# Two-block transformer forward: the first norm's weight and the forgetting heads laid out by features

**Profiler page.** One profiled execution on the slowest core, in us unless ns is written; L12 is line 12 of the kernel. 1 busy time (PEld: TensorE's weight loads), 2 busy tenths in 40 slices (PEclk: granted clock), 3 DMA queues, 4 the chain that ended last, 5 costly groups with the idle time before them and its releaser, 6 DMA issues.

```text
span 2359.8 us, 33769 instructions
## 1 busy us (share of the span) xinstructions
PE 2349.6 (100%) x13228; PEld 2026.4 (86%) x13228; DVE 1539.9 (65%) x1397; ACT 1200.6 (51%) x1205; POOL 71.3 (3%) x48
## 2 busy tenths in 40 slices
PE   9999999999999999999999999999999999999999
PEld 7889899888888898888888888888888888888887
DVE  5666865566666787556667666467667667467666
ACT  5446664544544485445445445655445445555444
POOL 0000410000000023000000000000000000000000
PEclk9999999999999999999999999999999999999999
DMA  8655544466565563446566556546565556644653
GB/s 280 192 192 179 161 132 164 153 195 194 174 207 187 174 196 126 143 152 202 190 195 214 192 187 196 182 143 191 193 193 190 190 184 196 187 161 155 211 181 121
DMA packets 328777, 427.96 MB, mean 181 GB/s; under 512 B 15521, under 2 KB 294177, under 8 KB 328434
## 3 DMA queue, kind: packets, MB, share of 16 engines
q1 hardware_dynamic: 324688, 412.47, 54.9%
q10 hardware_dynamic: 3970, 14.17, 1.7%
q0 software_dynamic: 32, 0.07, 0.0%
HBM read 425.60 MB, written 1.05 MB: 181 GB/s over the span
## 4 chain that ended last, share of the span: by engine, by line
PE 95%; DVE 2%; ACT 2%; issue 1%; POOL 0%; ACTq 0%; DVEq 0%
PE ps L1054 25%; PE ps L983 17%; PE ps L984 17%; PE ps L985 17%; PE ps L1058 13%; PE ps L996 2%; PE ps L1229 1%; DVE wlo L1568 1%; ACT whi L499 0%; ACT arena L513 0%; PE ps L1384 0%; PE ps L1362 0%; PE ps L968 0%; PE ps L1293 0%; DVE xn L1835 0%
## 5 line engine op out<-in xcount | busy, mean ns | idle before, releaser
L1568 DVE TENSOR_TENSOR wlo<-raw,whi 128x2048 fp32r<-128x2048 f32 x390 | 896.2, 2299 | 520.7 <-ACT whi L499 520.4
L499 ACT ACTIVATE whi<-raw 128x2048 fp32r<-128x2048 f32 x392 | 746.7, 1905 | 572.4 <-PE ps L985 345.3
L1054 PE MATMUL ps<-hT,whi 128*128 128x512 f32 x2560 | 610.7, 390 | 0.0
L1054 PEld LDWEIGHTS ps<-hT,whi 128*128 128x128 f32 x2560 | 474.9, 188 | 95.0
L983 PE MATMUL ps<-whi,hT 128*128 128x512 f32 x926 | 373.5, 403 | 0.6 <-DVE hT L2026 0.3
L985 PE MATMUL ps<-whi,hT 128*128 128x512 f32 x926 | 362.0, 391 | 0.0
L984 PE MATMUL ps<-wlo,hT 128*128 128x512 f32 x926 | 361.4, 390 | 0.0
L1058 PEld LDWEIGHTS ps<-hT,wlo 128*128 128x128 f32 x2560 | 329.3, 191 | 13.1
L1058 PE MATMUL ps<-hT,wlo 128*128 128x256 f32 x2560 | 333.3, 283 | 0.0
L983 PE MATMUL ps<-whi,aT_hi 128*128 128x512 f32 x640 | 250.0, 391 | 0.0
L984 PE MATMUL ps<-wlo,aT_hi 128*128 128x512 f32 x640 | 249.9, 391 | 0.0
(11 more groups left out here) (285 smaller groups left out, 1967.4 us busy)
## 6 DMA issues: line engine op xcount, KB each, us to landing
raw<-in_w_ffn SPq DMA_DIRECT2D x264, 512.0 KB, 4.4
raw<-in_w_in SPq DMA_DIRECT2D x144, 512.0 KB, 4.8
raw<-in_ffn_w_down SPq DMA_DIRECT2D x88, 512.0 KB, 4.3
raw<-in_ffn_w_up SPq DMA_DIRECT2D x86, 512.0 KB, 4.0
raw<-in_ffn_w_gate SPq DMA_DIRECT2D x86, 512.0 KB, 4.9
raw<-in_w_out SPq DMA_DIRECT2D x32, 512.0 KB, 4.4
gain<-in_gains ACTq DMA_DIRECT2D x16, 512.0 KB
raw<-in_cross_wk SPq DMA_DIRECT2D x16, 512.0 KB, 4.2
```

Of the source, the lines that this page charges most:

```text
L499: act.activation(whi[:, s, :, 0:cols], raw[:, s, :, 0:cols], ACT.Copy).then_inc(hi_ready, 1)
L1054: pe.matmul(ps[:, G + n, :], whi[:, s, k, n * P:(n + 1) * P], both[k], start=first and k == 0, stop=False, skip_group_check=True)
L1568: dve.tensor_tensor(wlo[:, s, :, 0:cols], raw[:, s, :, 0:cols], whi[:, s, :, 0:cols].bitcast(F32), ALU.subtract).then_inc(lo_ready, 1)
```

**Starting point.**

- time, median of 3 (lowest to highest): 2362.13 us (2357.01 to 2362.51)
- time of the profiled execution: 2362.36 us
- its span: 2359.8 us
- TensorE busy (matmuls): 2349.6 us, 100%
- VectorE busy: 1539.9 us, 65%
- ScalarE busy: 1200.6 us, 51%
- chain that ended last, TensorE's share: 95%
- VectorE, mean of one weight subtraction, 128x2048 (L1568): 2299 ns
- HBM read: 425.60 MB, 181 GB/s over the span

**Task.**

```python
for l in range(DEPTH):                       # DEPTH = 2, D_FF = 2816
    x = x + 0.5 * swiglu(rms_norm(x, ffn1_norm[l]), w_gate[l], w_up[l], w_down[l])
    x = x + hybrid_mixer(rms_norm(x, mix_norm[l]), w_in[l], lb_all[l], ...)
    x = x + memory_cross_attention(rms_norm(x, cross_norm[l]), rms_norm(mem, mem_norm[l]), ...)
    x = x + 0.5 * swiglu(rms_norm(x, ffn2_norm[l]), ...)
return rms_norm(x, final_norm)

# forgetting attention, 8 heads of 64, in the mixer
c = jnp.cumsum(logf, axis=-1)
s = jnp.einsum('bhqd,bhkd->bhqk', q_blk, k) * dh ** -0.5
s = s + (c_blk[..., :, None] - c[:, :, None, :])
s = jnp.where(kpos[None, :] <= qpos[:, None], s, -jnp.inf)
p = jax.nn.softmax(s, axis=-1)
o = jnp.einsum('bhqk,bhkd->bhqd', p, v)
...
return jnp.concatenate([o_h, o_f], axis=-1) @ w_out
```

**Change tried.** The weight of the first norm is loaded as 8 rows of 128, turned by one small transpose and kept as one number per partition; the raw input is turned first and the weight applied to the turned piece, on VectorE. The loads of the input, the identity and the weight stand on other queues and in another order, the filler products at the start are divided otherwise, and the first unit's products have an order of their own. In the forgetting heads the probabilities are scaled by the inverse sums before they are turned (a new step on VectorE, `fox_norm`), and the product takes the values as the stationary side, two heads at a time on the two halves of the output's partitions; the output has features on partitions, is split straight from PSUM, and its two pieces are not turned any more. The negated maximum is made by the reduction itself. Three orders on VectorE change: one `split_lo` ahead of the loop of `zf`, the splits around the forgetting heads, and one `head_lo` ahead of a `cross_norm`.

```diff
-BUSY = (9, 3)
+BUSY = (8, 1, 2)
 S_A, S_B = 5, 2
-V_A, V_B = 29, (12, 10)
+V_A, V_B = 28, (12, 10)
...
-                            if k:
-                                xt = x[0].rearrange("(t p) d -> p t d", p=P)
-                                for i in range(TB, PIECES):
-                                    sp.dma_start(piece(xres, i), piece(xt, i)).then_inc(x_loaded[i], 16)
+                            xt = x[0].rearrange("(t p) d -> p t d", p=P)
+                            for i in ((0,), (2, 3))[k]:
+                                sp.dma_start(piece(xres, i), piece(xt, i)).then_inc(x_loaded[i], 16)
...
-            act.dma_start(gain[0:1, :], gains[0:1, :]).then_inc(gain_loaded, 16)
-            xt = x[0].rearrange("(t p) d -> p t d", p=P)
-            for i in range(TB):
-                act.dma_start(piece(xres, i), piece(xt, i)).then_inc(x_loaded[i], 16)
+            act.dma_start(ident[:, :], eye).then_inc(ident_loaded, 16)
+            act.dma_start(gain[0:KT, 0:P], gains[0:1, :].rearrange("o (k p) -> (o k) p", p=P)).then_inc(gain_loaded, 16)
+            act.dma_start(piece(xres, 1), piece(x[0].rearrange("(t p) d -> p t d", p=P), 1)).then_inc(x_loaded[1], 16)
...
-                    turn_out(T, (0,))
+                    def rounded(i):
+                        h, t = divmod(i, 2)
+                        act.wait_ge(xn_ready, i + 1)
+                        act.activation(hT_hi[:, t, 4 * h:4 * h + 4, :], piece(xn, i).rearrange("p (k c) -> p k c", k=4), ACT.Copy).then_inc(turn_hi, 1)
+
+                    rounded(1)
                     first_split_hi(0, 1)
-                    turn_out(T, (1,))
+                    rounded(2)
                     first_split_hi(1, 0)
-                    turn_out(T, (2,))
+                    rounded(3)
...
-                    if h >= 2:
-                        act.wait_ge(a_out, l * X_HEADS + h - 1)
+                    if h // 2 == 2:
+                        act.wait_ge(turned, PIECES * T3 + 1)
+                    elif h >= 2:
+                        act.wait_ge(a_out, 2 * l + h // 4 + 1)
                     act.activation(fp_t[h % 2], ps[:, G + 1, 0:384], ACT.Copy).then_inc(a_pT, 1)
...
-                turn_out(T3, (0, 1))
+                for i in (0, 1):
+                    act.wait_ge(turned, PIECES * T3 + 3 + i)
+                    act.activation(hT_hi[:, i, 0:4, :], ps[:, TR + i, :].rearrange("p (k c) -> p k c", k=4), ACT.Copy).then_inc(turn_hi, 1)
...
-                turn_out(T3, (2, 3))
+                for i in (0, 1):
+                    act.wait_ge(turned, PIECES * T3 + 1 + i)
+                    act.activation(hT_hi[:, :, 4 + 2 * i:6 + 2 * i, :], ps[:, ACC + 2 + i, :].rearrange("p (k t c) -> p t k c", k=2, t=TB),
+                                   ACT.Copy).then_inc(turn_hi, 1)
...
-            pe.wait_ge(first_ones, 2)
-            def spread_gain(n):
-
-                pe.matmul(ps[:, GAIN_BANKS[n], :], ones_row, gain[0:1, n * 512:(n + 1) * 512], start=True, stop=True).then_inc(first_gain, 1)
-
+            pe.wait_ge(first_ones, 1)
             keep_busy(BUSY[0])
+            pe.wait_ge(ident_loaded, 16)
             pe.wait_ge(gain_loaded, 16)
-            spread_gain(0)
-            keep_busy(BUSY[1])
-            pe.wait_ge(ident_loaded, 16)
+            pe.transpose(ps[:, GAIN_BANK, 0:KT], gain[0:KT, 0:P], ident[0:KT, 0:KT]).then_inc(first_gain, 1)
...
+            def first_turn(i):
+
+                h, t = divmod(i, 2)
+                pe.wait_ge(x_loaded[i], 16)
+                if h:
+                    pe.wait_ge(xn_ready, i - 1)
+                for k in range(4):
+                    mm = pe.transpose(ps[:, TR + t, k * P:(k + 1) * P], piece(xres, i)[:, k * P:(k + 1) * P], ident[:, :])
+                mm.then_inc(turned, 1)
+
+            def first_tokens(banks):
+
+                pe.wait_ge(turn_hi, 1)
+                pe.wait_ge(first_hi, 1)
+                for k in range(2):
+                    pe.matmul(ps[:, banks[0], :], hT_hi[:, 0, k, :], whi[:, 0, k, :], start=k == 0, stop=False, skip_group_check=True)
+                pe.wait_ge(turn_lo, 1)
+                for k in range(2):
+                    pe.matmul(ps[:, banks[0], :], hT_lo[:, 0, k, :], whi[:, 0, k, :], start=False, stop=False, skip_group_check=True)
+                pe.wait_ge(first_lo, 1)
+                for k in range(2):
+                    pe.matmul(ps[:, banks[0], :], hT_hi[:, 0, k, :], wlo[:, 0, k, :], start=False, stop=False, skip_group_check=True)
+                pe.wait_ge(turn_lo, 2)
+                for t, k in ((1, 0), (1, 1), (0, 2), (0, 3), (1, 2), (1, 3)):
+                    if (t, k) == (0, 2):
+                        pe.wait_ge(first_lo, FIRST_COUNT[0, 2])
+                    if (t, k) == (0, 3):
+                        wait_weights(0, 0, 0)
+                    if (t, k) == (1, 2):
+                        first_turn(2)
+                    mm = split_product(ps[:, banks[t], :], hT_hi[:, t, k, :], hT_lo[:, t, k, :], whi[:, 0, k, :], wlo[:, 0, k, :], t == 1 and k == 0, False)
+                mm.then_inc(unit_done, 1)
+                first_turn(3)
...
-                    spread_gain(1)
+                    first_turn(0)
+                    keep_busy(BUSY[1])
+                    first_turn(1)
+                    keep_busy(BUSY[2])
...
-                    pe.wait_ge(a_prob, l * X_HEADS + h + 1)
+                    pe.wait_ge(a_norm, l * X_HEADS + h + 1)
                     if h:
                         pe.wait_ge(a_pT, l * X_HEADS + h)
-                    for k in range(3):
-                        mm = pe.transpose(ps[:, G + 1, k * P:(k + 1) * P], fp[:, h % 2 * 384 + k * P:h % 2 * 384 + (k + 1) * P], ident[:, :])
+                    for k, to in enumerate((1, 2, 0)):
+                        mm = pe.transpose(ps[:, G + 1, to * P:(to + 1) * P], fp[:, h % 2 * 384 + k * P:h % 2 * 384 + (k + 1) * P], ident[:, :])
                     mm.then_inc(a_turn, 1)
 
-                def fox_out(h):
-
-                    pe.wait_ge(a_pT, l * X_HEADS + h + 1)
-                    v = [fv[:, t * 512 + h * 64:t * 512 + (h + 1) * 64] for t in range(TB)]
-                    o = [ps[:, ACC + 2 + t, h * 64:(h + 1) * 64] for t in range(TB)]
-                    p = [fp_t[h % 2][:, n * P:(n + 1) * P] for n in range(3)]
-                    pe.matmul(o[0], p[2], v[0], start=True, stop=True)
-                    pe.matmul(o[1], p[0], v[0], start=True, stop=False)
-                    pe.matmul(o[1], p[1], v[1], start=False, stop=True).then_inc(a_out, 1)
+                def fox_out(p):
+
+
+                    pe.wait_ge(a_pT, l * X_HEADS + 2 * p + 2)
+                    heads = [(ps[64 * n:64 * n + 64, ACC + 2 + p // 2, p % 2 * SEQ:(p % 2 + 1) * SEQ], 2 * p + n) for n in range(2)]
+                    for t, at in ((0, slice(0, SEQ)), (1, slice(P, SEQ))):
+                        for o, h in heads:
+                            mm = pe.matmul(o[:, at], fv[:, t * 512 + h * 64:t * 512 + (h + 1) * 64], fp_t[h % 2][:, (0, SEQ)[t]:(SEQ, 384)[t]],
+                                           start=t == 0, stop=t == 1, skip_group_check=True)
+                    mm.then_inc(turned if p % 2 else a_out, 1)
 
                 def fox(j):
 
                     if j < X_HEADS and j % 2 == 0:
                         fox_scores(j // 2)
-                    if j >= 3:
-                        fox_out(j - 3)
+                    if j >= 4 and j % 2 == 0:
+                        fox_out(j // 2 - 2)
...
-                output(0, l, A_OUT, T3, T_next=T4, taken=10)
+                def mixed(n):
+                    return lambda: pe.wait_ge(turn_lo, PIECES * T3 + n)
+
+                wait_piece(T3, 0, 0)
+                tall_unit(0, l, A_OUT, from_hT(0), ACC, True, False, then={0: free(10), 1: mixed(3), 2: mixed(4)}, order=(0, 2, 1, 3))
+                tall_unit(0, l, A_OUT + 1, from_hT(2), ACC, False, False)
+                tall_unit(0, l, A_OUT + 2, from_hT(4), ACC, False, False)
+                tall_unit(0, l, A_OUT + 3, from_hT(6), ACC, False, True, signal=acc_done, then=turn_ahead(0, T4))
...
+            def first_features(i):
+
+                h, t = divmod(i, 2)
+                dve.wait_ge(x_loaded[i], 16)
+                dve.sem_inc(x_ready, 1)
+                dve.wait_ge(turned, i + 1)
+                dve.tensor_tensor(piece(xn, i).rearrange("p (k c) -> p k c", k=4), ps[:, TR + t, :].rearrange("p (k c) -> p k c", k=4),
+                                  hst[:, 0, 4 * h:4 * h + 4].unsqueeze(2).broadcast_to([P, 4, P]), ALU.mult).then_inc(xn_ready, 1)
+
+            def first_rest_of(i):
+
+                h, t = divmod(i, 2)
+                dve.wait_ge(turn_hi, i + 1)
+                at = lambda m: m[:, t, 4 * h:4 * h + 4, :]
+                dve.tensor_tensor(at(hT_lo), piece(xn, i).rearrange("p (k c) -> p k c", k=4), at(hT_hi).bitcast(F32), ALU.subtract).then_inc(turn_lo, 1)
...
-            dve.memset(ones_row, 1.0).then_inc(first_ones, 1)
```

(114 more changed lines are left out.)

**After the run.** Change in run time: -0.21%.

| | before | after |
|---|---|---|
| median | 2360.95 us | 2354.33 us |
| lowest to highest, 20 executions each | 2356.73 to 2362.51 | 2353.83 to 2356.49 |
| profiled execution, its own time | 2362.36 us | 2353.93 us |
| its span | 2359.8 us | 2352.1 us |
| TensorE busy | 2349.6 us | 2338.3 us |

The ratio after to before is 0.9979 with a 95% interval of 0.9973 to 0.9985: the kernel is faster by about 5 us, or 0.21%, less than half of the 0.47% forecast. (The two medians are 6.6 us apart, the two means 5.3 us.) The kernel before does not have one time: its 20 executions lie in three groups, 5 at 2356.7 to 2357.0 us, 5 at 2358.9 to 2360.1 and 10 at 2361.8 to 2362.5, and the profile of before is of the last group.

What follows compares the result with a forecast made beforehand. TensorE, busy for 2349.6 of 2359.8 us, was taken to bound the kernel. Savings of 4.5 + 2 (heads), 1.4 (orders) and 3 (start) sum to 10.9 us, so 2362.1 becomes 2351 us, range 2345.5 to 2356.5.

Steps and rivals of the forecast that it cites:

- forgetting heads: Forgetting heads, two layers: a pair takes 0.66 us, not 1.22, saving 4.5 us; eight transposes dropped per layer save about 2 us.
- start: Start of the kernel: two spreading products and the multiplication ahead of the first turn go; 3 us counted of their 4 us.
- orders: VectorE's order: TensorE's two waits for a weight's low part, 1.4 us, should go with the split that moves ahead.
- The strongest way to be slower: Forgetting heads: TensorE waits for all 16 scalings of 0.9 us and two heads do not overlap; 2370 us; slower with 0.03.

**Why the prediction was right in its direction and wrong in its size.**

The prediction was 2351 us, 10.9 us or 0.47% faster, in three terms: forgetting heads 6.5 us, start 3 us, orders 1.4 us. Measured were 2354.33 us, and a ratio of 0.9979 (0.9973 to 0.9985), about 5 us. Of the three terms the heads gave 4.6 us and the orders 0.6 us by the traces; the start gave nothing over all executions.

**The main cause of the gain is TensorE's shorter work in the forgetting heads.** With heads and orders alone the kernel had a ratio of 0.9973 (0.9963 to 0.9984), and each group of its executions was 5.4 to 6.1 us below that of the kernel before. The place of TensorE's instructions in the traces divides this into 4.6 us of the heads and 0.6 us of the order of `head_lo` (VectorE's low part of the cross attention's activations, taken ahead of a scaling). That TensorE bounds the kernel and passes its savings on to the end, as the forecast had it, held there.

**The heads were mis-sized: 6.5 us forecast, 4.6 us measured.** That two heads on the two halves of the output's partitions overlap was right, also with 256 columns. The records of the two heads start 6 ns apart in the trace. But the forecast counted 0.66 us for a pair, by 0.22 us for each 128 columns, and the trace shows 0.81 us: 0.05 us more in the first pass, and 0.1 us from the last narrow product to the full-width transpose behind it. Two of the four pairs in a layer come straight behind a full-width product, and the step into the narrow ones took 0.32 us there, 0.1 us more than into the old ones. With these the eight pairs gave 3.0 us and not 4.5. The Trainium skill (TensorEngine Tiling (Array Packing), When to Use Tiling) has twofold column tiling for a stationary side of up to 64 columns; the overlap in this trace, with starts 6 ns apart, agrees. The two pieces of the output that are no longer turned gave 0.78 us in each layer and 1.6 us in all, not 2 us. The forecast took the recorded 1.04 us of eight transposes as their cost, although such records overlap with the next instruction; to the next start they took 0.79 us, as two lines of the trace before show:

```profile
360.60 1.04 PE L996 MATMUL ps<-ident,xn 128*128 128x128 f32 x8
361.39 0.47 PE L983 MATMUL ps<-whi,hT 128*128 128x512 f32 x1
```

**The start is the step that failed in its mechanism: 3 us forecast, nothing measurable over all executions.** With the new start alone the kernel took 2359.84 us against 2360.91 us, ratio 0.9999 (0.9989 to 1.0009). The forecast counted that two products of a row of ones, which spread the norm's weight over the partitions, would go with 4 us, and took only 1 us off for the weights that would then limit. Two things were missed.

First, the two spreading products were taken at 2.07 us each from one trace, in which TensorE ran at the slow one of its two levels (1.2 against 2.4 GHz, by the pace: 0.43 us for 512 columns, later 0.23) until 17.2 us. In another execution with the same instructions at the start the pace doubled while the first of them ran, and it took 1.33 us. The executions of the kernel before lie in three groups between 2356.6 and 2362.5 us; an early lasting rise, a rise with a fall again and a late rise would be such a series, and the traces show the last of these for 2362.36 us and the middle one in the kernel with heads and orders alone; the first was not caught in a trace of that start, so this part is inferred. The nearest trace is of the kernel before with four fillers more: there the doubled pace came at 6.4 us and lasted, and TensorE was 3.6 us ahead of the late one. The mean granted clocks of 24 executions fit it: 0.998 or 0.999 in the middle group, where the clock would have fallen again, and 1.000 in both others. Against the lowest group the new start is 2.6 us slower (lowest against lowest time), against the highest about 2 us faster. What the change is worth thus hangs on how often the kernel before starts fast: in another series, on another chip, 7 of its 13 executions were in the lowest group, with a median of 2357.02 us, and the changed kernel was not timed beside them. The Trainium skill (TensorE: Matmul & The Clock Gate, What's actually happening) says that the number of slow matmuls at the start differs from run to run of one kernel. The traces agree: with the same fillers ahead the pace doubled at about 4.2, 5.2 and 5.6 us, and between 6.2 and 6.8 us, in four executions with the new start.

Second, the order of work on the other engines took back most of the lead. The first product came 3.7 us earlier and TensorE was 5.7 us ahead at 14 us, then it waited twice for 1.8 us for the low part of the second weight unit, and was 2.4 us ahead at 22 us. The cause is the order on ScalarE and VectorE, not the transfer. ScalarE sat idle for 4.91 us for the third piece of the input, which TensorE turned only at 13.44 us, with the landed weights behind it. With the splits placed ahead of the late pieces these waits fell from 3.6 us to nothing (0.4 us for the input came in their place), and the kernel took 2350.86 us, 3.5 us less (2.5 us between the two traced executions). The pace itself was worth little there: with 3 fillers at the start instead of 8 it doubled only at 10.9 us, and TensorE was 0.42 us later at 14 us and as much behind the two waits. The clock can also fall behind such a wait: in the trace with the new start alone (2361.66 us) it fell behind the first of them, and nothing of the lead was left at 30 us. The six executions of the changed kernel with a mean granted clock of 0.998 took 2355.9 to 2356.5 us, and may be of this kind; none of them was traced.

**The orders: 1.4 us forecast, 0.6 us measured, from another line than the one priced.** The forecast was that moving a weight's split ahead on VectorE takes away TensorE's two waits of 0.7 us for it. These waits went, but TensorE waited 1.6 us more further on, at the recurrent heads' level products, where it reads what VectorE writes. With only this split put back, the two waits returned and the later ones fell from 2.2 to 0.6 us, with TensorE in the same place within 0.1 us. VectorE is busy for 35.4 of the 37 us from 232 to 269 us, so changing the order of its work moved the wait within the stretch. The `head_lo` order, which the forecast left at nothing, gave 0.3 us per layer, of which the table of waits had shown about half (0.3 us in all for both layers); the rest is likely the slower first product behind an idle TensorE, which no run isolates.

**The strongest way to be slower did not occur.** The forecast named VectorE's 16 scalings of the probabilities, at 0.9 us each, as work that TensorE might wait for. One took about 0.65 us (319.84 to 320.49 us), and TensorE waited nowhere in the forgetting heads for them, as forecast.

**What to carry to other kernels.**

Read a wait by what its engine does for the next 30 us: where the releaser is busy throughout, another order moves the wait and does not take it away. When a stage's first instruction is brought forward, follow the longest fixed queue order on the other engines to the second and third unit of weights, since here that order, and not the transfer, took back 3.3 of 5.7 us of lead. Before a price is taken from a start, look at the spread of the times: if the kernel has several levels, a single trace prices only one of them.

**What the runs showed of the hardware.**

- TensorE's pace at the start differed with what it had done, and from one execution to the next. With full-array products from 1.16 us on, and one small transpose among them, it doubled at about 4.2, 5.2 and 5.6 us, and between 6.2 and 6.8 us, in four traces. With an idle stretch from 2.8 to 4.3 us among them it doubled at about 10.9 us (one trace). With a one-row product from 5.43 us it doubled at 17.2 us in one execution and while that product ran in another. The granted clock in the profile's rows reads 1.00 in these first microseconds in all cases, so the pace has to be read from the distance of the starts (0.213 or 0.11 us for a record of 128 columns of fp32).
- A short wait can cost more than its length. In the kernel with the new start alone TensorE fell to the slow pace at 18.8 us, just behind a wait of 1.8 us, and the granted clock was 0.57 from 18 to 24 us. In the changed kernel with 3 fillers it was half for 3.4 us behind a wait of 2.15 us at 883 us. In the trace of the changed kernel the clock held behind the same waits of 1.8 us, so it is not sure to happen.
- Transposes followed the clock like products: 0.213 us from start to start before the rise and 0.109 us behind it, in the changed kernel at 5.3 and 7.0 us. The Trainium skill (TensorE: Matmul & The Clock Gate, Part 4: PE-mode transpose) says that the full clock does not engage for transposes; this trace shows them at the full pace once it is granted, and the measurement decides.
